# Gated projection and gates of a hybrid decoder block, multiplied in high and low parts

## The diff under test

The last 24 blocks of the projection are loaded into the two slots of `w_raw`, split into `w_hi` (ScalarE) and `w_lo` (GpSimd for units 0 to 9 and 11, VectorE for the rest) and multiplied in three float32r products. The normalized input is split as well, into `x_hi` and `h_lo`. `x_hi` lies where the residual `xT` was, so `xT` is written to DRAM during the projection and read back before the output projection adds to it. The convolution's second input half (`u_pair(1)`) comes ahead of `choose(1, 7, 16)`.

```diff
+        (x_hi,), _ = place(used["xT"][0], [("x_hi", (P, KD, NT), F32R)])
...
+        x_dram = nc.dram_tensor("x_scratch", (P, KD, NT), F32, kind="Internal").ap()
...
+        HI_AT = {3: 16, 5: 17, 9: 18, 11: 19, 15: 20, 17: 21, 21: 22, 25: 23}
...
# SyncE
+                    if 4 * g + j == 6:
+                        sp.wait_ge(S_("iTp_ready"), 1)
+                        sp.wait_ge(S_("ping_free"), 17)
+                        sp.wait_ge(S_("pong_free"), 17)
+                    for k in {6: (0, 1, 2), 7: (3, 4, 5), 8: (6, 7)}.get(4 * g + j, ()):
+                        sp.dma_start(x_dram[:, k, :], xT[:, k, :]).then_inc(S_("x_moved"), 16)
...
-                native_load(m, win_v[:, 4 * (m % 2):4 * (m % 2) + 4, col:col + 256], 1024)
+                if m < NB + 2:
+                    sp.wait_ge(S_("ring_used"), N_RING + (11, 14)[m - NB])
+                load(UA + m - NB, win_v[:, 4 * (m % 2):4 * (m % 2) + 4, col:col + 256], m % 2, 1024)
...
             for i in range(4):
+                for k in (2 * i, 2 * i + 1):
+                    sp.dma_start(xT[:, k, :], x_dram[:, k, :]).then_inc(S_("x_moved"), 16)
                 load(UM + 4 + i, vc[:, :, 256 * i:256 * i + 256], i % 2, 1024)
...
# TensorE, mix_unit (gate_half likewise)
-                pe.wait_ge(S_(f"ring{(NB + n) % RING}"), native_count(NB + n))
-                wt = wn[:, SLOT[(NB + n) % 6], :].rearrange("p (k n) -> p k n", k=4)
-                for m in range(2):
...
-                            mm = pe.matmul(ps[:, 4 * half + 2 * m + hf_, 0:HALF], wt[:, k, m * P:(m + 1) * P],
-                                           h32[:, 4 * (n % 2) + k, hf_ * HALF:(hf_ + 1) * HALF],
-                                           start=(n % 2 == 0 and k == 0), stop=(n % 2 == 1 and k == 3))
+                unit(UA + n, n % 2, x_hi, h_lo, 4 * (n % 2), 4, half, n % 2 == 0, n % 2 == 1, between)
...
-                if n == 6:
+                if n == 7:
                     probs_turn()
...
# ScalarE: high parts of x between the index scores' relus, of the weights at fixed places
+                        if j < 2:
+                            act.wait_ge(S_("x_moved"), 64 + 16 * KD)
+                            for k in range(4 * j, 4 * j + 4):
+                                act.wait_ge(S_("hf_ready"), KD + k + 1)
+                                act.activation(x_hi[:, k, :], h32[:, k, :], ACT.Copy).then_inc(S_("hhi_ready"), 1)
...
+                    for n in (4, 5, 6):
+                        hi(UA + n)
+            hi(UA + 7)
             act.wait_ge(S_("shift_ready"), 1)
...
+            hi(UA + 8)
+            hi(UA + 9)
...
# VectorE
+            u_pair(1)
...
             choose(1, 7, 16)
+            gate_lo(10)
             choose(2, 0, 2)
-            u_pair(1)
             prompt_qk(1)
+            gate_lo(12)
...
-            choose(2, 2, 16)
-            choose(3, 0, 2)
+            choose(2, 2, 8)
+            gate_lo(13)
+            choose(2, 8, 16)
             own_heads(0)
-            choose(3, 2, 16)
+            gate_lo(14)
+            choose(3, 0, 6)
+            gate_lo(15)
+            choose(3, 6, 16)
...
# VectorE, steps of prompt attention
                 if 1 <= i < 32:
                     conv_tap(i - 1)
+                if i - 1 in HI_AT:
+                    gate_lo(HI_AT[i - 1])
...
# GpSimd: low parts of x and of the weights among the gathers
+                if 52 <= sent[0] < 56:
+                    for k in range(2 * sent[0] - 104, 2 * sent[0] - 102):
+                        pool.wait_ge(S_("hhi_ready"), KD + 1 + k + 1)
+                        pool.tensor_tensor(h_lo[:, k, :], h32[:, k, :], x_hi[:, k, :].bitcast(F32), ALU.subtract).then_inc(S_("h_ready"), 1)
+                if sent[0] == 60:
+                    pool.wait_ge(S_("ring_used"), N_RING + 13)
+                    lo(UA)
                 gather()
-            for j in range(3):
-                gather_values(j)
+            pool.wait_ge(S_("ring_used"), N_RING + NB)
+            lo(UA + 1)
+            lo(UA + 2)
             pool.wait_ge(S_("logits_ready"), NS + 1)
             pool.memset(zq[:, :, :, :], 0.0).then_inc(S_("zq_zero"), 1)
+            gather_values(0)
+            lo(UA + 3)
+            lo(UA + 4)
+            gather_values(1)
+            lo(UA + 5)
+            gather_values(2)
+            lo(UA + 6)
             pool.wait_ge(S_("shift_ready"), 1)
             pool.memset(zq2[:, :, :, :], 0.0).then_inc(S_("zq_zero"), 1)
+            for n in range(7, 10):
+                lo(UA + n)
             for j in range(3, 32):
+                if j == 5:
+                    pool.wait_ge(S_("lo_ready"), UA + 11 + 2)
+                    lo(UA + 11)
                 gather_values(j)
```

More of the change, by code:

```diff
@@ L279, in native_count @@
             return 16 * (RING_AT.count(m % RING) + m // RING + 1)
-        UM = UA
+        UM = UA + 24
         UO = UM + 8
@@ L523, in _ @@
                     col = (COL_GC, COL_GA)[n // 8] + 256 * (n % 8 // 2)
-                native_load(m, win_v[:, 4 * (m % 2):4 * (m % 2) + 4, col:col + 256], 1024)
+                if m < NB + 2:
+                    sp.wait_ge(S_("ring_used"), N_RING + (11, 14)[m - NB])
+                load(UA + m - NB, win_v[:, 4 * (m % 2):4 * (m % 2) + 4, col:col + 256], m % 2, 1024)
+                while m < NB + 2 and sent[0] < (62, NS)[m - NB]:
+                    query_load(sent[0])
+                    sent[0] += 1
                 if m == 22:
@@ L527, in _ @@
                         sp.dma_start(stn[:, b, :], inp["state_conv"][0, 4 * b:4 * b + 4].rearrange("s t c -> (s t) c")).then_inc(S_("state_in"), 16)
-                if n == 10:
+                if n == 6:
                     sp.wait_ge(S_("qk_ready"), 3)
@@ L534, in _ @@
             va = inp["w_aout"].rearrange("o (k p) n -> p (o k) n", p=P)
-            sp.wait_ge(S_("ring_used"), N_RING + 35)
             load(UM, va[:, :, 0:256], 0, 1024)
-            sp.wait_ge(S_("ring_used"), N_RING + 38)
             load(UM + 1, va[:, :, 256:512], 1, 1024)
-            sp.wait_ge(S_("ring_used"), N_RING + NATIVE)
+            sp.wait_ge(S_("unit_used"), UM - 1 + 3)
             for i in range(4):
@@ L648, in rows_unit @@
                 for k in range(4):
-                    pe.wait_ge(S_("h_ready"), KD + kc0 + k + 1)
+                    pe.wait_ge(S_("h_ready"), 2 * KD + kc0 + k + 1)
                     for m in range(2):
@@ L663, in seventh @@
                 if i == 1:
-                    pe.wait_ge(S_("h_ready"), 2 * KD + j + 1)
+                    pe.wait_ge(S_("h_ready"), 3 * KD + j + 1)
                 if j == 0:
@@ L802, in _ @@
                 if t == 0:
-                    pe.wait_ge(S_("xp_in"), 64)
+                    pe.wait_ge(S_("x_moved"), 64)
                     for f in range(8):
@@ L1059, in mix_unit @@
             def mix_unit(n, between=None):
-                if n == 0:
-                    pe.wait_ge(S_("hf_ready"), 2 * KD)
+                if n < 2:
+                    pe.wait_ge(S_("h_ready"), KD + 4 * n + 4)
                 if n == 2:
@@ L1073, in mix_unit @@
                 half = 1 if n in (2, 3) else 0
-                pe.wait_ge(S_(f"ring{(NB + n) % RING}"), native_count(NB + n))
-                wt = wn[:, SLOT[(NB + n) % 6], :].rearrange("p (k n) -> p k n", k=4)
-                for m in range(2):
[L1077 to L1080, removed]
-                            mm = pe.matmul(ps[:, 4 * half + 2 * m + hf_, 0:HALF], wt[:, k, m * P:(m + 1) * P],
-                                           h32[:, 4 * (n % 2) + k, hf_ * HALF:(hf_ + 1) * HALF],
-                                           start=(n % 2 == 0 and k == 0), stop=(n % 2 == 1 and k == 3))
-                mm.then_inc(S_("ring_used"), 1)
+                unit(UA + n, n % 2, x_hi, h_lo, 4 * (n % 2), 4, half, n % 2 == 0, n % 2 == 1, between)
             def values(j):
@@ L1193, in gate_half @@
                 if m == 0:
-                    pe.wait_ge(S_(f"ring{(NB + n) % RING}"), native_count(NB + n))
+                    pe.wait_ge(S_("lo_ready"), UA + n + 3)
                 if n % 2 == 0:
                     pe.wait_ge(S_("mix_free" if m else "sgb_ready"), n // 2 - 2)
-                wt = wn[:, SLOT[(NB + n) % 6], :].rearrange("p (k n) -> p k n", k=4)
+                hi = w_hi[:, n % 2, :].rearrange("p (k n) -> p k n", k=4)
+                lo = w_lo[:, n % 2, :].rearrange("p (k n) -> p k n", k=4)
                 for k in range(4):
[L1199 to L1202, removed]
+                    for w, x, fst in ((hi, x_hi, True), (hi, h_lo, False), (lo, x_hi, False)):
+                        for hf_ in range(2):
+                            mm = pe.matmul(ps[:, 2 * m + hf_, 0:HALF], w[:, k, m * P:(m + 1) * P],
+                                           x[:, 4 * (n % 2) + k, hf_ * HALF:(hf_ + 1) * HALF],
+                                           start=(n % 2 == 0 and k == 0 and fst), stop=(n % 2 == 1 and k == 3 and w is lo))
```

(45 more changed lines are left out.)

## The computation

```python
def project_in(h, w_in, g_q, g_k, pos):
    a_glu, b_glu, q, k, v, qi, ki, wi, gc, ga = jnp.split(h @ w_in, SPLIT_AT, axis=-1)
    u = a_glu * jax.nn.sigmoid(b_glu)
    ...
    return u, q, k, v, qi, ki, wi, jax.nn.sigmoid(gc), jax.nn.sigmoid(ga)

xp = xp + 0.5 * swiglu_ffn(rms_norm(xp, g_ffn1[l]), w_ffn1_in[l], w_ffn1_out[l])
up, qp, kp, vp, qip, kip, wip, gcp, gap = project_in(rms_norm(xp, g_mix[l]), ...)
conv_p, st_p = conv_branch(up, ...)              # 31 taps, layer norm, silu, w_cout
att_p = prompt_sparse_attention(qp, kp, vp, qip, kip, wip)     # 128 keys for each query
att_s = sample_sparse_attention(qs, kss, vss, ..., page_table, ...)   # 256 keys, paged cache
x = x + (gate_c * conv_out + gate_a * (att @ w_aout)) @ w_o
x = x + 0.5 * swiglu_ffn(rms_norm(x, g_ffn2[l]), w_ffn2_in[l], w_ffn2_out[l])
```

## The kernel as it stood

| | |
|---|---|
| time, median of 3 (lowest to highest) | 1571.1 us (1569.26 to 1574.91) |
| profiled execution: time, span in the trace | 1573.45 us, 1571.7 us |
| busy: TensorE, VectorE, GpSimd, ScalarE | 94%, 69%, 38%, 32% |
| first feed-forward, from the weights in parts on | about 200 to 600 us |
| index, queries, keys and values (`wn` by `xg`) | 599.8 to 727.7 us |
| gated projection and first gates (L1081) | 728.1 to 865.1 us |
| prompt attention, with the other gates (L1200) | 867.7 to about 1050 us |
| merge, second feed-forward | from about 1050 us |

### Profiler output for the unedited kernel

How to read it: one execution, slowest core, us unless ns; L and a number is a source line. 1 busy time by engine, 2 the same in 40 slices (tenths; PEclk the granted TensorE clock), 3 DMA queues, 4 the chain that set the end, 5 groups by cost and what they waited for, 6 DMA issues and landing times. The chain is left out here.

```text
span 1571.7 us, 20798 instructions
## 1 busy us (share of the span) xinstructions
PE 1483.1 (94%) x8219; PEld 1149.2 (73%) x8219; DVE 1086.5 (69%) x1658; ACT 506.0 (32%) x773; POOL 590.8 (38%) x420
## 2 busy tenths in 40 slices
PE   5988999989999988989989989999999999999998
PEld 2333488767888866436766546679999999999998
DVE  1256299999994798889796786566679866565221
ACT  2333322111211222131222344463345544453211
POOL 2001264444337866657125776013121644520000
PEclk8998999999999999999999999999999999999999
DMA  9995154222225887959338876032422233222222
GB/s 346 376 380 178 56 82 106 93 80 81 81 81 194 285 290 252 338 153 359 113 98 290 274 244 196 29 134 97 134 67 81 81 108 95 82 67 74 76 87 93
DMA packets 156930, 248.75 MB, mean 158 GB/s; under 512 B 11965, under 2 KB 104909, under 8 KB 156571
## 3 DMA queue, kind: packets, MB, share of 16 engines
q1 hardware_dynamic: 131742, 164.22, 32.3%
q0 software_dynamic: 23104, 76.16, 15.4%
q10 hardware_dynamic: 1989, 7.07, 1.2%
HBM read 237.58 MB, written 10.20 MB: 158 GB/s over the span
## 5 line engine op out<-in xcount | busy, mean ns | idle before, releaser
L2654 POOL TENSOR_TENSOR w_lo<-w_raw,w_hi 128x1024 fp32r<-128x1024 f32 x65 | 164.5, 2531 | 292.8 <-ACT w_hi L1305 292.7
L688 PE MATMUL ps<-bh,wqr 128*128 128x288 f32 x936 | 206.5, 297 | 2.7 <-DVE wqr L1852 2.0
L1305 ACT ACTIVATE w_hi<-w_raw 128x1024 fp32r<-128x1024 f32 x88 | 91.5, 1040 | 315.7 <-PE ps L639 249.2
L2710 POOL DMA_INDIRECT kv<-cache_k,idxT x128 | 141.6, 1106 | 71.9 <-DVE kprod L2363 39.1
L2722 POOL DMA_INDIRECT kv<-cache_v,idxT x128 | 131.8, 1030 | 86.8 <-PE ps L1096 49.1
L688 PEld LDWEIGHTS ps<-bh,wqr 128*128 128x128 f32 x936 | 156.6, 189 | 3.5 <-DVE wqr L1852 2.2
L639 PE MATMUL ps<-h_hi,w_hi 128*128 128x512 f32 x352 | 139.4, 396 | 2.9 <-DVEq L2154 1.7
L639 PE MATMUL ps<-h_hi,w_lo 128*128 128x512 f32 x352 | 138.0, 392 | 0.0
L639 PE MATMUL ps<-h_lo,w_hi 128*128 128x512 f32 x352 | 138.0, 392 | 0.0
L704 PE MATMUL ps<-a_hi,wqr 128*128 128x288 f32 x704 | 122.3, 295 | 0.0
L1081 PE MATMUL ps<-h,wn 128*128 128x288 f32 x448 | 114.5, 415 | 5.2 <-DVE U_p L2195 3.7
(11 more groups left out here) (490 smaller groups left out, 3265.3 us busy)
## 6 DMA issues: line engine op xcount, KB each, us to landing
w_raw<-w_ffn_in SPq DMA_DIRECT2D x56, 512.0 KB, 3.8
wq<-w_ffn_in SPq DMA_DIRECT2D x40, 512.0 KB, 3.6
wn<-w_in SPq DMA_DIRECT2D x36, 512.0 KB, 6.7
qb<-q_scratch SPq DMA_DIRECT2D x64, 256.0 KB, 5.6
ring<-w_ffn_in SPq DMA_DIRECT2D x28, 512.0 KB, 9.6
w_raw<-w_ffn_out SPq DMA_DIRECT2D x24, 512.0 KB, 3.5
wq<-w_ffn_out SPq DMA_DIRECT2D x20, 512.0 KB, 3.5
ring<-w_ffn_out SPq DMA_DIRECT2D x14, 512.0 KB, 10.1
```

The lines of the kernel that those rows point to most:

```text
L688: mm = pe.matmul(ps[:, bank + m, 0:HALF], w[:, k, m * P:(m + 1) * P], b[:, j, k, :], start=(j in (0, 1, 5) and k == 0 and fst), stop=(k == ...
L1305: act.activation(w_hi[:, slot, 0:n], w_raw[:, slot, 0:n], ACT.Copy).then_inc(S_("hi_ready"), 1)
L2654: pool.tensor_tensor(w_lo[:, slot, 0:n], w_raw[:, slot, 0:n], w_hi[:, slot, 0:n].bitcast(F32), ALU.subtract)\
L2710: pool.indirect_dma_start(kv[:, n % KV, c, :], None, rows[0], bass.IndirectOffsetOnAxis(ap=idxT[:, c, n:n + 1], axis=0))\
```

## A guess before measuring

TensorE is 92 to 96% busy, GpSimd's value gathers the tighter limit, VectorE's choosing a second floor. 16 less 4, 5 in the gathers and 6 behind make about 23 us: 1549 us, 1530 to 1570 (eight in ten).

## Measured

The edit cost 1.2% of the run time.

The changed kernel takes 1589.01 us (median of 9, 1583.63 to 1591.76) against 1571.01 us of the kernel before beside it: 1.0116 times as long, 95% interval 1.0099 to 1.0132. It is 18 us slower.

What follows compares the result with a forecast made beforehand.

Steps and rivals of the forecast that it cites:

- The saving on TensorE: Between 600 and 1050 us, 384 products fall from 203.0 to 152.4 us: 50 us off TensorE, not all expected.
- Less 4 for low parts that delay GpSimd's key gathers: Ahead of the value gathers, GpSimd's new low parts delay its key gathers and take 4 us off the saving.
- Nine units ahead of the gathers save 16 us: Nine projection units ahead of GpSimd's value gathers (from about 811 us) save 9 x 1.8 = 16 us.
- a floor: VectorE's choosing, about 110 busy us of the 139 before the steps, gives a second floor near GpSimd's value gathers.
- Gathers and steps: From the ninth projection unit on: 5 us saved in GpSimd's value gathers, 6 behind them from six gate halves.
- The slow case that was named: ScalarE and GpSimd block on weight slots, gathers slip, TensorE idles and drops its clock: near 1585 us; chance of slower 0.17.

## Afterwards

### Why the prediction was wrong

The forecast was 23 us faster; the kernel became 18 us slower. The main cause is that GpSimd's new subtractions hold up VectorE: while GpSimd runs an instruction that reads operands from SBUF, a VectorE instruction with two operands there waits. By the timeline VectorE loses 17 us to the new subtractions before the first half of the convolution input is done. With GpSimd writing zeros in place of subtracting, in the same order and with the same signals, the changed kernel took 1568.2 us in place of 1589.0, so 21 us less. GpSimd's low parts also took it 30.8 us there in place of 41.7, and how much of the 21 us is due to that is not shown.

**The saving on TensorE: right in size.** The prediction took a product from 0.51 to 0.40 us. Three matmuls measured 0.133 us each, so 0.40.

**"Less 4 for low parts that delay GpSimd's key gathers": the step that failed.** The prediction charged GpSimd's new low parts 4 us, counting only its queue; with all of them left out the changed kernel took 1562.1 us, so they cost 27. The eight subtractions for the input (11.0 us) and the eleven for weights (2.4 us and more each) that GpSimd does here also cost VectorE's time: four weighted sums of 128 by 512 took 6.67 us in place of 3.40 with a pair of subtractions inside. Put alone into the kernel before, eight such GpSimd passes stretched the same sums to 6.40 us and made that kernel slower, ratio 1.0033 (1.0010 to 1.0057). The Trainium skill, "SBUF — State Buffer", section "Who interferes with whom", says that a VectorE instruction with two SBUF inputs contends with a GpSimd instruction that reads SBUF and not with one that only writes it; the traces agree on both halves, 6.67 us beside subtractions and 3.40 beside zeros.

**"Nine units ahead of the gathers save 16 us": true for the gathers, but it did not reach the end.** The prediction let what TensorE's first nine projection units save, less the 4 us, arrive at the end of the kernel, so 12 us. With zeros written GpSimd's gathers behind these units did start 11.2 us earlier than in the kernel before (801.02 against 812.21 us), and TensorE started the first step's logits 9.3 us earlier (857.99 against 867.26). But then it waited 13.1 us for VectorE, which masked them at 875.6 us, 3.8 later than before. VectorE was named as a floor, but not put into the sum, and the 110 us given for its choosing are all that it does from 727 to 866 us; the choosing is about 57. In the kernel before it already came last to the steps, masking those logits at 871.8 us. On its way it had waited 13.5 us for a result of TensorE, the eighth group of value rows; the trace names no releaser, but TensorE's products of that group end at 849.5 us:

```profile
849.60 0.69 DVE L2511 TENSOR_TENSOR mz<-ps,headmask 128x512 f32<-128x512 f32 x1 [13.52 <-issue]
```

With zeros written this wait is gone, as faster units should have it. But VectorE makes five low parts of weights there (6.1 us), waits 7.4 us for ScalarE's high parts of them, and had begun the convolution input 7 us later, of which 5.0 were a longer wait for ScalarE's root. Of the miss of 40 us, 21 go with the zeros and about 16 are this term: 12 us earlier were forecast, 3.8 later were found. The remaining 3 are not explained.

**Gathers and steps: right in size, partly by luck.** 5 and 6 us were forecast within and behind the gathers; the 32 steps took 158.1 us in place of 168.5, 10.4 less. But the steps also had a longer lead: they began 75 us behind the start of GpSimd's long row of value gathers, where it was 60 in the kernel before. With zeros written the lead was 75 us too, and the steps took 158.1. With half of VectorE's last choosing left out the lead was 63 us, and the steps took 165.7; they began 11.9 us earlier, and the kernel took 1585.1 us, not told apart from 1589.0. So GpSimd's gathers do hold the steps back, as the prediction said, and in the changed kernel the 10.4 us came in part because VectorE's lateness gave them time.

**The slow case that was named** had ScalarE and GpSimd blocked on weight slots, TensorE idle and its clock down, at 1585 us. The number is near, and parts of it are there: the projection's second unit waits 9.7 us for its low part, since its weights are loaded behind key queries that wait for VectorE's products, and the granted clock is 0.66 in that stretch, after the idle time. But this is not the main part. Without the low part of the input alone, all weight slots as they were, 10 of the 18 us went (1578.9 us), and the wait fell only to 7.5 us.

What stays open is how the remaining gain could be had: even the 1562.1 us with all of GpSimd's low parts left out are only a ratio of 0.9944 (0.9921 to 0.9968) to the kernel before, so 0.3 to 0.8% faster. An order in which VectorE chooses the later blocks' keys inside the steps was not tried.

### What to carry to other kernels

Elementwise work handed to GpSimd isn't free for VectorE: where VectorE's instructions have two SBUF operands and its chain is the tight one, count GpSimd's time a second time on VectorE where it reads operands. Moving that work beside VectorE's choosing, whose rounds kept their length, or into its waits is the way these runs suggest; it was not tried. Before forecasting from the busiest engine, look which engine arrives last at the next meeting point; a busy share of 94% beside one of 69% did not show that VectorE was the last here. A cheap test for such a coupling is to put the suspected side work alone into the old kernel, or to replace it by writes of about the same length.

### What the runs showed of the hardware that wasn't expected

VectorE's choosing passes unharmed, but a copy does not, though it has one operand too. Beside a subtraction of GpSimd from 814.64 to 817.04 us, the rounds of choosing in the changed kernel keep their length (0.43, 0.09 and 0.41 us, as in the kernel before). The copy at 792.35, beside a subtraction from 791.36, takes 1.70 us in place of 0.42. Beside GpSimd's writes of zeros the same copy still took 1.58 us, so writes seem to hold a copy up as well. VectorE's timeline in the changed kernel:

```profile
792.35 1.70 DVE L2503 COPY L<-nlog 64x512 f32<-64x512 f32 x1 [0.69 <-PE ps L1119]
...
807.11 2.82 DVE L2514 TENSOR_TENSOR L<-L,small 64x2560 f32<-64x2560 f32 x1
...
814.98 0.43 DVE L2470 MAX8 m<-bias_new 128x8 f32<-128x256 f32 x1
815.44 0.09 DVE L2471 MATCH_VALUE_LOAD bias_new<-m,bias_new 128x8 f32 x1
815.52 0.41 DVE L2471 MATCH_REPLACE8 bias_new<-m,bias_new 128x256 f32<-128x256 f32 x1
```

It works in the other direction as well. GpSimd's timeline, same subtraction three times:

```profile
801.06 2.40 POOL L2698 TENSOR_TENSOR w_lo<-w_raw,w_hi 128x1024 fp32r<-128x1024 f32 x1 [1.24 <-ACT w_hi L1311]
807.98 4.20 POOL L2698 TENSOR_TENSOR w_lo<-w_raw,w_hi 128x1024 fp32r<-128x1024 f32 x1 [4.52 <-ACT w_hi L1311]
814.64 2.40 POOL L2698 TENSOR_TENSOR w_lo<-w_raw,w_hi 128x1024 fp32r<-128x1024 f32 x1 [2.46 <-ACT w_hi L1311]
```

The middle one began 0.87 us into VectorE's two-operand product at 807.11, which ran until 809.93, and took 1.80 us longer. Here VectorE had started first and kept GpSimd waiting; the copy above is the other case.
